# Gate and up products of a SwiGLU layer: high weights against high and low rows side by side, one bank for each product

### What does this kernel compute?

```python
D_MODEL = 1024
SEQ = 256
DEPTH = 2
D_FF = -(-8 * D_MODEL // (3 * 256)) * 256
...
        h = rms_norm(x, ffn_norm_g[l])
        x = x + (jax.nn.silu(h @ w_gate[l]) * (h @ w_up[l])) @ w_down[l]
    return x
```

### Which lines change?

For each step of depth the high weights are now multiplied with the high and the low rows in one matmul of 512 columns, and the low weights with the high rows in one of 256 columns, added to the first half. The gate's sum and up's sum of a block each have a bank of their own (banks 6 and 7 for even blocks, 4 and 5 for odd ones). VectorE sums the two halves of a bank with a reduction that reads 512 and writes 256 columns: the gate's once the gate is full, up's once up is full. The later multiplications then read two operands in SBUF each. The row of scales goes through accumulator bank 3.

```diff
--- before.py
+++ after.py
@@ -434,7 +434,14 @@
         std3, rstd3 = st3[:, 28:30], st3[:, 30:32]
         ps = ctx.enter_context(nc.psum_tensor("ps", [P, 8, 512], F32))
-        FF_BANK = 6
+        def ff_banks(u):
+            return (4, 5) if u else (6, 7)
+        def ff_halves(u, k):
+            return ps[:, ff_banks(u)[k], :].rearrange("p (s t) -> p t s", s=2)
         acc = [ps[:, i, :] for i in range(4)]
         def probs(k):
@@ -524,7 +531,7 @@
         early_split = sem("early_split")
         last = sem("layer_last")
         banks1, banks2 = plan1(), plan2()
-        assert [4 + banks1.slot[f"fT{i}"] for i in range(2)] == [FF_BANK, FF_BANK + 1]
+        assert [(4 + banks1.slot[f"fT{i}"]) for i in range(4)] == [*ff_banks(0), *ff_banks(1)]
         def bank(banks, name):
             return ps[:, 4 + banks.slot[name], :]
@@ -775,7 +782,26 @@
                                   signal if end else None)
                     w.owed += 1
-            def hidden_blocks(w, n, ups, unroll, at_bank, rest_turned, scales_spread):
+            def mm_side_by_side(w, parity, k, ww, d, signal):
+                b = ps[:, ff_banks(parity)[k], :]
+                end = d == DT - 1
+                def high():
+                    w.mm(b.rearrange("p (s t) -> p s t", s=2), ww[0][:, d, :], hT_both[:, :, d, :], d == 0, end,
+                         signal if end else None)
+                def low():
+                    w.mm(b[:, 0:SEQ], ww[1][:, d, :], hT_hi[:, d, :], False, False)
+                if d == 0:
+                    high()
+                    low()
+                else:
+                    low()
+                    high()
+            def hidden_blocks(w, n, ups, unroll, rest_turned, scales_spread):
@@ -791,15 +817,13 @@
                     return w_hi[slot], w_lo[slot]
                 def way_in(at, i, parity, owed):
-                    o = ps[:, at_bank + parity, :]
                     for k in range(ups):
                         ww = [x.rearrange("p (d c) -> p d c", d=DT) for x in chunk(at + k, i)]
                         w.owed += owed
-                        owed = 0
+                        owed = 1
                         for d in range(DT):
                             w.rows(d)
-                            w.mm3(o[:, k * SEQ:(k + 1) * SEQ], part(ww, ALL, d), part(hT, ALL, d), d == 0, d == DT - 1,
-                                  None if d < DT - 1 else hid_full if k == ups - 1 else w_used)
+                            mm_side_by_side(w, parity, k, ww, d, hid_full)
                 def way_out(at, i, parity, u, owed, start, stop):
                     ww = chunk(at, i)
@@ -823,7 +847,6 @@
                 def first_way_in():
-                    o = ps[:, at_bank, :]
                     ww = []
                     for some in (range(DT // 2), range(DT // 2, DT)):
                         for k in range(ups):
@@ -832,9 +855,9 @@
                             for d in some:
                                 if k == 0:
                                     w.rows(d)
-                                w.mm3(o[:, k * SEQ:(k + 1) * SEQ], part(ww[k], ALL, d), part(hT, ALL, d), d == 0 and k == 0,
-                                      d == DT - 1 and k == ups - 1,
-                                      None if d < DT - 1 else hid_full if k == ups - 1 else w_used)
+                                mm_side_by_side(w, 0, k, ww[k], d, hid_full)
+                            if k == 0 and some[-1] == DT - 1:
+                                w.owed += 1
                             if k == 0 and some[0] == 0:
                                 rest_turned()
@@ -1000,11 +1023,10 @@
                     rows_turned(w, B, "fT", (2, 3))
                 def scales_spread():
-                    b = open_bank(pe, B, "rB")
                     pe.wait_ge(rdiag_ready, TT)
-                    w.mm(b[:, 0:SEQ], ones, rdiag.rearrange("p t c -> p (t c)"), True, True, bank_full)
-                hidden_blocks(w, FF_BLOCKS, 2, 2, FF_BANK, rest_turned, scales_spread)
+                    w.mm(acc[3][:, 0:SEQ], ones, rdiag.rearrange("p t c -> p (t c)"), True, True, bank_full)
+                hidden_blocks(w, FF_BLOCKS, 2, 2, rest_turned, scales_spread)
             def block2():
                 B = banks2
@@ -2002,18 +2024,22 @@
                                                              op0=ALU.mult, op1=ALU.subtract)
                         ins.then_inc(emptied["dve"], 1)
-            def gated(i, unroll, u, base, ups, value, gate, free):
+            def gated(i, unroll, u, base, ups, free):
                 s = u % 2
+                done = i * (4 * unroll) + 4 * u
+                full, high = gated_hid[:, s, :], hidw_hi[:, s, :]
+                dve.wait_ge(hid_full, i * (2 * unroll) + 2 * (u + 1))
+                V.tensor_reduce(full, ff_halves(s, 1), AX_X, ALU.add).then_inc(gate_step, 1)
                 dve.wait_ge(hid_ready, i * unroll + (u + 1))
                 if free:
                     first = isinstance(i, int) and i == 0 and u < 2
                     dve.wait_ge(w_used, base + u - 1 if first else i * (unroll * (ups + 1)) + (base + (ups + 1) * (u - 1) + ups))
-                full, high = gated_hid[:, s, :], hidw_hi[:, s, :]
-                V.tensor_tensor(full, value, gate, ALU.mult).then_inc(gate_step, 1)
-                V.tensor_tensor(high, value, gate, ALU.mult).then_inc(gate_step, 1)
-                dve.wait_ge(gate_step, i * (2 * unroll) + 2 * (u + 1))
+                dve.wait_ge(gate_step, done + 2)
+                V.tensor_tensor(high, full, hid[:, s, :], ALU.mult).then_inc(gate_step, 1)
+                V.tensor_tensor(full, full, hid[:, s, :], ALU.mult).then_inc(gate_step, 1)
+                dve.wait_ge(gate_step, done + 4)
                 V.tensor_tensor(hidw_lo[:, s, :], gated_hid[:, s, :], hidw_hi[:, s, :].bitcast(F32),
                                 ALU.subtract).then_inc(hidw_ready, 1)
@@ -2217,18 +2243,20 @@
                 step(V.reciprocal(rstd_x, std_x))
                 step.settle()
                 dve.sem_inc(r_ready, 1)
-                step(V.tensor_copy(r_rows, take_bank(dve, B, "rB")[:, 0:SEQ]))
+                dve.wait_ge(bank_full, B.index["rB"] + 1)
+                step(V.tensor_copy(r_rows, acc[3][:, 0:SEQ]))
                 step.settle()
                 def scaled(i, u):
-                    dve.wait_ge(hid_full, i * 2 + (u + 1))
-                    V.tensor_tensor(hid[:, u, :], ps[:, FF_BANK + u, 0:SEQ], r_rows, ALU.mult).then_inc(gate_scaled, 1)
+                    dve.wait_ge(hid_full, i * 4 + (2 * u + 1))
+                    V.tensor_reduce(hid[:, u, :], ff_halves(u, 0), AX_X, ALU.add).then_inc(gate_step, 1)
+                    dve.wait_ge(gate_step, i * 8 + (4 * u + 1))
+                    V.tensor_tensor(hid[:, u, :], hid[:, u, :], r_rows, ALU.mult).then_inc(gate_scaled, 1)
                 base = N1 - 3 * FF_BLOCKS
-                up = lambda u: ps[:, FF_BANK + u, SEQ:2 * SEQ]
                 for u in range(2):
                     scaled(0, u)
-                    gated(0, 2, u, base, 2, hid[:, u, :], up(u), False)
+                    gated(0, 2, u, base, 2, False)
                     if l == 0 and u == 0:
                         angles_of_positions()
                     elif l == 0:
@@ -2240,7 +2268,7 @@
                 with dve.Fori(1, FF_BLOCKS // 2) as i:
                     for u in range(2):
                         scaled(i, u)
-                        gated(i, 2, u, base, 2, hid[:, u, :], up(u), True)
+                        gated(i, 2, u, base, 2, True)
                 for t in range(TT):
                     for c in range(2):
                         dve.wait_ge(out_full, LAST_SUMS1 - 2 * TT + 2 * t + c + 1)
```

### What does the profiler show before the change?

The page is one execution under the profiler, slowest core; times in us unless marked ns, Lnnn a source line. Parts: engine busy times, 40 slices in busy tenths (PEclk is TensorE's granted clock), DMA queues, the critical chain, the costliest instruction groups (busy, mean ns, idle before and its releaser), DMA issues.

```text
span 2218.5 us, 26832 instructions
## 1 busy us (share of the span) xinstructions
PE 1923.7 (87%) x8560; PEld 1263.7 (57%) x8560; DVE 1418.0 (64%) x3211; ACT 946.4 (43%) x2288; POOL 1180.6 (53%) x799
## 2 busy tenths in 40 slices
PE   8999999999999889888777777898898887777876
PEld 7889998889989755443223232397554442232322
DVE  7443228542127888776777766578887777767665
ACT  6644436644446643433334333356434333333332
POOL 6759876759883145676344444131465664444441
PEclk9999999999999999999999999999999999999999
DMA  5536655536656499999999999774999999999997
GB/s 190 159 112 193 195 172 167 161 115 200 187 166 241 152 394 420 421 422 421 422 421 422 421 422 421 311 251 145 387 420 421 421 421 422 421 422 421 422 422 301
DMA packets 119146, 700.17 MB, mean 316 GB/s; under 512 B 14464, under 2 KB 14464, under 8 KB 52992
## 3 DMA queue, kind: packets, MB, share of 16 engines
q0 software_dynamic: 73728, 536.90, 58.3%
q1 hardware_dynamic: 44752, 161.95, 22.8%
q10 hardware_dynamic: 560, 0.01, 0.0%
HBM read 697.77 MB, written 1.05 MB: 315 GB/s over the span
## 4 chain that ended last, share of the span: by engine, by line
PE 44%; DMA 38%; DVE 8%; ACT 3%; POOL 3%; issue 3%; SPq 0%; DVEq 0%; POOLq 0%; ACTq 0%
PE ps L717 43%; DMA arena<-in_table,arena 21%; DMA late_row<-in_table,arena 13%; DMA row_sb<-in_table,arena 3%; DVE arena L2649 2%; POOL arena L1457 1%; POOL late_row L1457 1%; DVE late_row L2649 1%; POOL w_split L1369 1%; ACT diag L1840 1%; DMA raw<-in_stream 1%; DVE w_split L2264 1%; DVE arena L2286 1%; ACT w_split L1498 0%; ACT arena L1834 0%
## 5 line engine op out<-in xcount | busy, mean ns | idle before, releaser
L1369 POOL TENSOR_TENSOR w_split<-raw,w_split 128x1024 fp32r<-128x1024 f32 x224 | 548.4, 2462 | 300.8 <-ACT w_split L1498 160.8
L717 PE MATMUL ps<-late_row,diag 128*128 128x512 f32 x984 | 465.2, 613 | 117.8 <-ACT diag L1840 117.8
L717 PE MATMUL ps<-hT_both,w_split 128*128 128x256 f32 (+2 forms) x3968 | 506.8, 287 | 18.4 <-DVE hT_both L2349 17.6
L717 PEld LDWEIGHTS ps<-hT_both,w_split 128*128 128x128 f32 (+1 forms) x3968 | 490.5, 192 | 37.8 <-issue 28.3
L717 PE MATMUL ps<-arena,diag 128*128 128x512 f32 x904 | 422.7, 607 | 97.0 <-ACT diag L1840 97.0
L1457 POOL DMA_INDIRECT late_row<-in_table,arena x246 | 272.4, 1107 | 315.4 <-PE ps L717 273.4
L2649 DVE CUSTOM_DVE_ANT_0 late_row<-late_row,x_res 128x1024 f32<-128x1024 f32 x246 | 307.4, 1253 | 153.5 <-DMA late_row<-in_table,arena 149.8
L1457 POOL DMA_INDIRECT arena<-in_table,arena x226 | 259.2, 1147 | 274.7 <-PE ps L717 225.9
L717 PEld LDWEIGHTS ps<-late_row,diag 128*128 128x128 f32 x984 | 182.7, 194 | 384.5 <-ACT diag L1840 194.6
L2649 DVE CUSTOM_DVE_ANT_0 arena<-arena,x_res 128x1024 f32<-128x1024 f32 x226 | 286.0, 1275 | 150.3 <-DMA arena<-in_table,arena 148.4
L1498 ACT ACTIVATE w_split<-raw 128x1024 fp32r<-128x1024 f32 x260 | 272.5, 1057 | 195.5 <-DMA raw<-in_stream 176.0
(11 more groups left out here) (300 smaller groups left out, 1716.4 us busy)
## 6 DMA issues: line engine op xcount, KB each, us to landing
raw<-in_stream SPq DMA_DIRECT2D x266, 512.0 KB, 4.1
distances<-in_stream SPq DMA_DIRECT2D x14, 512.0 KB, 4.2
row_sb<-in_row SPq DMA_DIRECT2D x2, 2048.0 KB, 12.5
late_row<-in_table,arena POOLq DMA_INDIRECT x246, 30.0
arena<-in_table,arena POOLq DMA_INDIRECT x226, 26.6
arena<-in_sub SPq DMA_DIRECT2D x2, 1024.0 KB, 7.6
arena<-in_stream SPq DMA_DIRECT2D x4, 512.0 KB, 4.6
late_row<-in_stream SPq DMA_DIRECT2D x4, 512.0 KB, 4.0
```

The source lines that it names most:

```text
L717: ins = nc.tensor.matmul(o, lhsT, rhs, start=start, stop=stop)
L1369: pool.tensor_tensor(w_lo[pair], raws_at[RAW_HOME[at] if narrow == N2_NARROW else at % raws], w_hi[pair].bitcast(F32), ALU.subtract).then_ ...
```

### How fast was the old version?

| what | value |
|---|---|
| median of 3 runs | 2222.03 us (2220.1 to 2222.71) |
| span of the profiled execution | 2218.5 us |
| PE busy | 1923.7 us, 87% |
| DVE busy | 1418.0 us, 64% |
| ACT busy | 946.4 us, 43% |
| POOL busy | 1180.6 us, 53% |
| granted TensorE clock, all 40 slices | 9 tenths or more |
| PE in the windows 160 to 210, 210 to 260, 250 to 300 us | busy for 50.00 of 50.00 us in each |
| DVE busy in the same windows | 21.04, 15.93, 11.18 us |
| POOL busy in the same windows | 45.77, 44.00, 44.01 us |
| load of a raw chunk (512 KB), issue to landing | 4.1 us |
| ScalarE's copy of a chunk to its high part (L1498) | 1057 ns, x260 |
| GpSimd's low part (L1369), window 160 to 330 us | 2421 ns each, x61; 19.0 us of its idle time ended by ScalarE's copy, 0.8 us by PE |

### Did it help?

Change in run time: +0.49%.

The changed kernel takes 2232.14 us (median of 4 runs, 2230.24 to 2236.56) against 2221.53 us before: slower, with a ratio of 1.0049 and a 95% interval of 1.0036 to 1.0061. The span of its profiled execution is 2230.9 us.

A forecast was written before the change was run, and what follows sets the result against it. TensorE was taken to bound both feed-forward parts. Saving 0.17 us in each of 44 blocks gives 7.5 us, of which up to a quarter is eaten: 2222 - 6 = 2216 us, range 2205 to 2256.

The forecast's parts named there:

- The gain of the matmuls: Feed-forward way in on TensorE: 5.58 us instead of 5.75, 0.17 us less per block, 7.5 us over 44 blocks.
- VectorE's added arithmetic: Feed-forward blocks on VectorE: two added reductions of 0.68 us, and three multiplications whose operands now both lie in SBUF.
- Three openings, if the two products fit in one pause: GpSimd's pauses, about three per block, suffice for VectorE's gate scaling, both products together, and the low part.
- The result must be there 8.3 us after up is full: VectorE's deadline in a feed-forward block: 2.75 us way out plus 5.58 us way in; its chain just fits.
- 6.6 us is the worst case: VectorE's chain after up is full: 0.7 + 2.4 + 0.7 + 2.4 + 0.4 us at worst.
- The supply of weights: GpSimd, held up some 0.3 us by the pair with 0.2 us to spare, eats up to a quarter of the gain.
- The rival named: Feed-forward blocks: products need a fourth opening, most blocks 0.7 us longer, 2250 us; slower by over 0.2% given 0.35.

### Why was the prediction wrong?

The prediction was 2216 us, faster by 0.27%; measured were 2232.1 us, slower by 0.49%. The main cause: three VectorE multiplications per block (the scaling of the gate and the two products with up) lost their PSUM operand and now wait for GpSimd's subtractions, which make the low parts of the weights and take 2.4 us each; where GpSimd has no pause, each waits for the end of another one (a turn). At the start of each layer's feed-forward part this makes TensorE wait 4.4 us ahead of the first way out (a block's product with its down weights; the way in is its gate and up products) and then run these 12 matmuls mostly at half clock, which costs about 6.9 us per layer. Two runs show it: with up's sum and the gate's scaling in PSUM, same matmuls and same number of VectorE instructions, the kernel took 2217.1 us; with GpSimd's subtraction cut to an eighth of its columns, and the work of VectorE and TensorE left as it was, it took 2212.5 us. In the latter the multiplications fell from means of 1.2 to 1.9 us to 0.42 us. It also brings the low weights sooner, but in the changed kernel no wait of TensorE above 0.2 us in these parts was for weights.

- **The gain of the matmuls, 0.17 us in each of 44 blocks, 7.5 us in all: right.** The new way in takes 5.58 us, the figure that was worked out from 229 ns for a matmul of 512 columns and 120 ns for one of 256. With both reductions left out, and VectorE's other instructions as in the kernel before, the kernel took 2214.3 us, 7.0 us less than before.
- **VectorE's added arithmetic: right.** The two reductions of a block were put at 0.68 us each and take that, and they read PSUM without waiting for GpSimd.
- **"Three openings, if the two products fit in one pause": this step failed.** A block's multiplications with two SBUF operands and its low part were to pass in three pauses of GpSimd. The two products share a pause only where GpSimd is idle for long. The pauses, 0.23 and 0.37 us, were taken from later stretches of the kernel before, at 187 and 277 us, and held to be typical. At the first layer's start GpSimd ran six subtractions in a row (15.79 us from 148.26 us on); by the end of the first product, at 156.82 us, its next subtraction had begun (156.59), and the second product took 2.59 us. With the scaling and the low part that made four turns instead of three.
- **"The result must be there 8.3 us after up is full", and 6.6 us is the worst case: both failed at the start.** That deadline, 2.75 us of way out plus 5.58 us of way in, holds for every block but the first. Ahead of the first block's way out there is only the next block's way in, 5.58 us. And the 6.6 us left out the gate's own sum and scaling, which in the first block run only once the row of scales has been copied, from 152.04 to 154.28 us, behind the full banks. The low part was done 161.83 - 151.69 = 10.1 us after the second block's way in had begun, and TensorE stood still for 4.42 us. An estimate from these numbers: with 8.3 us to spend, the same chain would still have made it wait 2.0 us (161.98 - 151.69 - 8.3).
- **The clock was not in the sum.** After that wait the granted clock was 0.59 of 2.4 GHz in 160 to 165 us and 0.73 in the next 5 us, and the way out took 5.26 us instead of 2.75: 2.5 us in the first layer. So about a third of what a start lost came on top of the wait that it followed.
- **The supply of weights, thought to have 0.2 us to spare and to eat a quarter of the gain (the step from 2214.5 to 2216 us): not seen.** No run shows a loss there. With the sums read from PSUM the blocks of the first layer took 8.31 us each, all 20 distances, with no wait for weights.
- **The rival named (the two products don't share a pause, so most blocks need a fourth and take 9 us or more, 2250 us in all): right in its mechanism, too large in its size.** Away from the start, blocks took 8.50 and 8.40 us on average in the two layers, not 9 us or more. The engines fell into a pattern of two blocks in 16.97 us. In one block all four instructions wait; then ScalarE's silu, which waits for the scaled gate, holds back ScalarE's next copy, GpSimd runs dry for 1.84 us, and in the other block the last three instructions pass at once. This rival had its loss in most blocks, and it came at the two starts; that 2232 us lies between 2216 and 2250 us speaks for neither sum. The timelines of the changed kernel, DVE, then POOL, then ACT:

```profile
275.46 1.90 DVE L2254 TENSOR_TENSOR arena<-arena 128x256 f32<-128x256 f32 x1
...
278.03 0.43 DVE L2040 TENSOR_TENSOR hidw_hi<-arena 128x256 fp32r<-128x256 f32 x1
278.37 0.42 DVE L2041 TENSOR_TENSOR arena<-arena 128x256 f32<-128x256 f32 x1
278.82 0.42 DVE L2043 TENSOR_TENSOR hidw_lo<-arena,hidw_hi 128x256 fp32r<-128x256 f32 x1
...
286.64 2.62 DVE L2041 TENSOR_TENSOR arena<-arena 128x256 f32<-128x256 f32 x1
289.30 2.54 DVE L2043 TENSOR_TENSOR hidw_lo<-arena,hidw_hi 128x256 fp32r<-128x256 f32 x1
...
278.92 7.52 POOL L1391 TENSOR_TENSOR w_split<-raw,w_split 128x1024 fp32r<-128x1024 f32 x3 [1.84 <-ACT w_split L1520]
...
277.39 0.42 ACT L1570 ACTIVATE arena<-arena 128x256 f32<-128x256 f32 x1 [3.18 <-DVE arena L2254]
277.72 1.99 ACT L1520 ACTIVATE w_split<-raw 128x1024 fp32r<-128x1024 f32 x2
```

  So the steady blocks cost about what they had cost before: the 0.17 us saved in the matmuls were eaten by waits, not turned into a large loss. With the two products alone reading PSUM, every block from the third on took 8.31 us. That shows that it was the two products' turns that ate the gain; the kernel took 2222.0 us, with waits of 2.65 and 3.58 us left in the starts.
- **That the loss would sit in the first block** was the theory after the trace was read, and it fell: with only the first block of each layer reading PSUM, the kernel still took 2230.9 us. In the first layer the wait, now 4.46 us, moved to the second block's way out, behind an instruction for the position angles and four turns; in the second layer it came in three pieces (1.81, 0.53 and 1.56 us).

The Trainium skill, SBUF — State Buffer, section "Who interferes with whom", says that a VectorE instruction with two SBUF inputs contends with a GpSimd instruction that reads SBUF, that the lock is held for the whole instruction, and that one with at most one SBUF input outside the two-port modes does not contend. This case's traces agree: 0.42 us with a PSUM operand, 1.2 to 1.9 us in the mean without one, and 0.42 us again once GpSimd's instruction was short.

What stays open: how much of the start's loss in the runs with PSUM operands comes from the position-angle instructions. With both sums read from PSUM the trace has 7.23 us of them ahead of the block that waits, with the two products alone 4.8 us. With the reductions left out, TensorE still waited 0.37 and 1.11 us behind them. No run moved them elsewhere.

### What carries over to other kernels?

Before moving a VectorE operand from PSUM to SBUF, look at what GpSimd does at that time: a 0.4 us multiplication can cost a whole GpSimd instruction (2.5 us here), and a chain of them costs one each when GpSimd has no pause. Work out the deadline of a chain separately for the first pass of a pipeline, where it has no earlier stage to hide behind, and read the pauses of the other engine from that stretch, not from the steady one. Where the sum of two halves must be formed, its place can be a bank that has just become free, and a scaling can be done in the bank before the sum: the two together turned a kernel of 2232.1 us into one of 2217.1 us.

### What did the runs show of the hardware?

- Two queued VectorE instructions with two SBUF operands each do not pass together when GpSimd has its next instruction ready: from 154.99 to 161.83 us each of three such instructions ended 0.3 us after a subtraction of GpSimd's, and they took 1.83, 2.59 and 2.46 us; with GpSimd's subtraction cut short they took 0.42 us, and the low part, the third of them, 0.63 us in the mean.
- Instructions with a single small SBUF operand wait as well: a CAST of 128x2 elements took 0.15 us in the kernel before, where GpSimd stood idle at that time, and 2.32 us in the changed kernel, and with GpSimd's subtraction cut short it took 0.16 us.
- A wait of TensorE of 4.42 us brought the granted clock down for the matmuls behind it, which took 5.26 us for 2.75 us of work. With the two products alone reading PSUM, a wait of 2.65 us brought it down too, to 0.81 in 165 to 170 us and 0.51 in the next 5 us. Waits of 0.37 and 1.11 us, with the reductions left out, and one of 1.81 us, with only the first blocks reading PSUM, left it at 1.00.
- The paces of fp32r matmuls add up when two widths alternate: 229 ns for one of 512 columns and 120 ns for one of 256, each taken from stretches of one width alone, give 16 x 229 + 16 x 120 ns = 5.58 us, which was measured.
